# A hybrid decoder layer on eight cores: two turns of the token mixer moved from TensorE to SyncE's transposing transfers

## The edit

The turned output rows of all 16 tiles come from a transposing transfer that SyncE issues (SBUF to SBUF) straight into `ocatT`. The normed rows of tiles 8 to 15 are turned the same way, tile by tile, straight into `hTs`; VectorE then scales and shifts them there in place, eight operations for two tiles. The buffers' waits follow: the norm of tile t (10 and up) waits for the transfer of tile t-2, and step `x0` of tile t for the transfer of tile t-3. The first two reloads of `x` for the MLP stage take a place in SyncE's planned order. The plan is computed anew from the changed blocks, so the order of other blocks can change too.

```diff
-PE_MARKS += ["s1", "pr", "s3", "o", "tro"]
+PE_MARKS += ["s1", "pr", "s3", "o"]
-ACT_MARKS += ["vn", "Sb", "sq", "oc"]
+ACT_MARKS += ["vn", "Sb", "sq"]
@@ plan()
-        return [(e, "ht", 2 * g + a, 0, 1) for e in ("act", "dve") for a in range(2)]
+        return [(e, "ht", 2 * g + a, 0, 1) for e in (("act", "dve") if g < 2 else ("dve",)) for a in range(2)]
-        if t >= 4:
+        if t >= 10:
+            before = before + [("sp", "ht", t - 2, 0, 0)]
+        elif t >= 4:
             before = before + [("pe", "ht", t // 2 - 1, 0, 1)]
-    for p in range(NT // 2):
+    for p in range(4):
...
+    for t in range(8, NT):
+        late = [("dve", "ada", 11, 0, 0)] if t >= 12 else []
+        P.add("sp", ("ht", t, 0, 0), 0.6, -800, behind=[("act", "ln", t, 0, 2)] + late, listed=prior("sp", "ht", t, 0, 0, 8), extra=3.0)
+    for p in range(4, NT // 2):
+        u = 12 * (p // 2 - 1) + 4 * (p % 2) + 5
+        P.add("dve", ("ht", p, 0, 1), 1.2, u, behind=[("sp", "ht", 2 * p + a, 0, 0) for a in range(2)], listed=prior("dve", "ht", p, 0, 1))
@@ output projection, delta rule
-            P.add("pe", ("op", t, nh, 0), 0.855, u, behind=[("act", "dn", t, 0, "oc"), ...
+            P.add("pe", ("op", t, nh, 0), 0.855, u, behind=[("sp", "dn", t, 0, "oc"), ...
-        dn("pe", "x0", 0.23, [("dve", "W0")], [("pe", "dn", t - NSET, 0, "tro")] if t >= NSET else [], takes=["x0"])
+        dn("pe", "x0", 0.23, [("dve", "W0")], takes=["x0"])
+        if t >= NSET:
+            also(("pe", "dn", t, 0, "x0"), [("sp", "dn", t - NSET, 0, "oc")])
-        dn("pe", "tro", 0.24, [("dve", "onz")])
-        dn("act", "oc", 0.48, [("pe", "tro")])
+        dn("sp", "oc", 0.6, [("dve", "onz")])
+        P.blocks[("sp", "dn", t, 0, "oc")] = P.blocks[("sp", "dn", t, 0, "oc")][:7] + (3.0,)
@@ pe_program
-                    elif step == "tro":
-                        pe_at.wait_ge(*dve_mark(t, "onz"))
-                        t_free(T0_USE, T0_USE.index(("dn", t)), True)
-                        for hs in heads():
-                            i = pe.transpose(ptbs[0][:, hs], B.on[:, hs], ident)
-                        i.then_inc(inc, 1)
@@ act_program
-                    elif step == "oc":
-                        act_at.wait_ge(*pe_mark(t, "tro"))
-                        act.copy(out=ocatT[:, 0:4, t * 128:(t + 1) * 128], in_=v4(ptbs[0][:, 0:512])).then_inc(inc, 1)
@@ dve_program
+                    if idx >= 4:
+                        for a in range(2):
+                            row_landed(dve_at, 2 * idx + a)
+                        for kc in range(8):
+                            rows = hTs[g][:, kc, idx % 2 * 256:(idx % 2 + 1) * 256]
+                            dve.tensor_scalar(out=rows, in0=rows, scalar1=modc[:, 0, kc:kc + 1], scalar2=modc[:, 1, kc:kc + 1], op0=ALU.mult, op1=ALU.add).then_inc(hT_dve, 1)
+                        continue
@@ sp_program
+                elif kind == "ht":
+                    sp_at.wait_ge(ln_row, idx + 1)
+                    if idx >= 12:
+                        sp_at.wait_ge(ada_dve, ada_after[11])
+                    sp.dma_start_transpose(out=hTs[idx // 4][:, :, idx % 4 * 128:(idx % 4 + 1) * 128], in_=xn_of(idx)).then_inc(row_turned[idx % 2], 16)
+                elif kind == "xb":
+                    sp_at.wait_ge(ln_row, NT)
+                    for t in range(NT - 2, NT):
+                        row_landed(sp_at, t)
+                    sp.dma_start(out=XB[idx], in_=x_d[idx * 128:(idx + 1) * 128, :]).then_inc(xb_in[idx], 16)
+                elif kind == "dn":
+                    sp_at.wait_ge(*dve_mark(idx, "onz"))
+                    sp.dma_start_transpose(out=ocatT[:, 0:4, idx * 128:(idx + 1) * 128], in_=DNS[idx % NSET].on).then_inc(o_turned[idx % (2 * NSET)], 16)
```

More of the change, by code:

```diff
@@ L200, in plan @@
         P.add("act", ("ln", t, 0, 2), 1.06, u, behind=[("pool", "ln", t, 0, 1)], listed=prior("act", "ln", t, 0, 2))
-    for p in range(NT // 2):
+    for p in range(4):
         u = 12 * (p // 2 - 1) + 4 * (p % 2) + 5 if p >= 2 else -10 + p
         own = [("t0", ("ht", p)), ("t1", ("ht", p))] if p != 1 else []
[L205 to L208, removed]
+        P.add("pe", ("ht", p, 0, 1), 0.96 if p != 1 else MODULATED - 24.0, u, behind=[("act", "ln", 2 * p + a, 0, 2) for a in range(2)], listed=prior("pe", "ht", p, 0, 1), takes=own)
+        P.add("act", ("ht", p, 0, 1), 1.96, u, behind=[("pe", "ht", p, 0, 1)], listed=prior("act", "ht", p, 0, 1), gives=own[:1], least=MODULATED if p < 2 else 0.0)
+        P.add("dve", ("ht", p, 0, 1), 1.36, u, behind=[("pe", "ht", p, 0, 1)], listed=prior("dve", "ht", p, 0, 1), gives=own[1:], least=MODULATED if p < 2 else 0.0)
+    for t in range(8, NT):
[4 more added lines that the diff above has]
+        P.add("dve", ("ht", p, 0, 1), 1.2, u, behind=[("sp", "ht", 2 * p + a, 0, 0) for a in range(2)], listed=prior("dve", "ht", p, 0, 1))
     def last_of(g, m, eng):
@@ L297, in plan @@
             order = [("pe", "op", t, 0, 1)] if nh else [("pe", "op", t - 1, 1, 1)] if t else []
-            P.add("pe", ("op", t, nh, 0), 0.855, u, behind=[("act", "dn", t, 0, "oc"), ("dve", "op", 0, 0, 0)] + [("dve", "sc", t // 4 * 4 + c, 2, 2) for c in range(4)], listed=order, takes=ring)
+            P.add("pe", ("op", t, nh, 0), 0.855, u, behind=[("sp", "dn", t, 0, "oc"), ("dve", "op", 0, 0, 0)] + [("dve", "sc", t // 4 * 4 + c, 2, 2) for c in range(4)], listed=order, takes=ring)
             P.add("pe", ("op", t, nh, 1), 0.855, u - 0.5, listed=[("pe", "op", t, nh, 0)])
@@ L306, in plan @@
         g = t // GT
-        spot = {"pe": None, "act": None, "dve": None, "pool": None}
+        spot = {"pe": None, "act": None, "dve": None, "pool": None, "sp": None}
         def dn(eng, m, busy, behind=(), listed=(), takes=(), gives=()):
@@ L316, in dn @@
                 at[1].append(("t1", ("tr" if m == "kdec" else "tv", t)))
[L317 to L320, removed]
             chain = [spot[eng]] if spot[eng] else []
@@ L384, in plan @@
         u = -500 + t
+        P.add("sp", ("xb", t, 0, 0), 0.6, u, behind=[("act", "ln", NT - 1, 0, 2)] + [("sp", "ht", t2, 0, 0) for t2 in range(NT - 2, NT)], listed=prior("sp", "xb", t, 0, 0), extra=5.0)
         P.add("dve", ("lnb", t, 0, 0), 0.1, u, behind=[("act", "op", t, 1, 2), ("dve", "op", t, 1, 3)] + [("pe", "ssq", NT - 1, 0, 1)], listed=prior("dve", "lnb", t, 0, 3))
         P.add("pool", ("lnb", t, 0, 1), 0.95, u, behind=[("dve", "lnb", t, 0, 0)], listed=prior("pool", "lnb", t, 0, 5))
-        P.add("dve", ("lnb", t, 0, 2), 1.5, u, behind=[("pool", "lnb", t, 0, 1), ("act", "ln", NT - 1, 0, 2), ("pe", "ht", NT // 2 - 1, 0, 1)], listed=[("dve", "lnb", t, 0, 0)])
+        P.add("dve", ("lnb", t, 0, 2), 1.5, u, behind=[("pool", "lnb", t, 0, 1), ("sp", "xb", t, 0, 0)], listed=[("dve", "lnb", t, 0, 0)])
         P.add("dve", ("lnb", t, 0, 3), 1.5, u, behind=[("dve", "lnb", t, 0, 2)])
@@ L447 @@
         RING_DONE[(_kind, _idx, _part)] = 5 + len(RING_DONE)
-    if (_kind == "ht" and _idx != 1) or (_kind == "lnb" and _idx == 0) or (_kind == "dn" and _step == "tro"):
+    if (_kind == "ht" and _idx != 1) or (_kind == "lnb" and _idx == 0):
         T0_USE.append((_kind, _idx))
@@ L671, in build_program @@
         hT_dve = sem("hT_dve")
+        row_turned = [sem("row_turned%d" % i) for i in range(2)]
+        o_turned = [sem("o_turned%d" % i) for i in range(2 * NSET)]
         halo_set = sem("halo_set")
@@ L790, in acc_free, with o_landed, row_landed @@
                 eng.wait_ge(sc_dve, j + 1)
+        def o_landed(eng, t):
+            eng.wait_ge(o_turned[t % (2 * NSET)], 16 * (t // (2 * NSET) + 1))
+        def row_landed(eng, t):
+            eng.wait_ge(row_turned[t % 2], 16 * (t // 2 - 3))
         def old_group(eng, g, m):
@@ L840, in t_free @@
                     pe_at.wait_ge(hT_act if act_side else hT_dve, 4 * (j + 1))
-                elif was == "dn":
-                    pe_at.wait_ge(*act_mark(j, "oc"))
                 elif was in ("tr", "tv"):
@@ L889, in pe_program @@
                 elif kind == "gates":
-                    pe_at.wait_ge(hT_act, 8 * (idx + 1))
-                    pe_at.wait_ge(hT_dve, 8 * (idx + 1))
+                    pe_at.wait_ge(hT_act, 8 * min(idx + 1, 2))
+                    pe_at.wait_ge(hT_dve, 8 * (idx + 1) + 8 * max(idx - 1, 0))
                     if idx == 0:
@@ L920, in pe_program @@
                             pe_at.wait_ge(wout_rdy, 2)
-                        pe_at.wait_ge(*act_mark(idx, "oc"))
+                        o_landed(pe_at, idx)
                         pe_at.wait_ge(sc_dve, 4 * (idx // GT + 1))
@@ L995, in pe_program @@
                         pe_at.wait_ge(*dve_mark(t, "W0"))
+                        if t >= NSET:
+                            o_landed(pe_at, t - NSET)
                         ps = bank("x0")
@@ L1094, in pe_program @@
                         for t2 in range(NT - NSET, NT):
-                            pe_at.wait_ge(*act_mark(t2, "oc"))
```

(12 more changed lines are left out.)

## The computation

```python
for l in range(DEPTH):                       # DEPTH = 1, SEQ = 2048, D = 1024, D_FF = 4096
    mod = (c_act @ w_ada[l] + b_ada[l])[:, None, :]
    sh_m, sc_m, g_m, sh_f, sc_f, g_f = jnp.split(mod, 6, axis=-1)
    h = rmsnorm(x, pre_mix_norm_w[l]) * (1.0 + sc_m) + sh_m
    y = token_mixer(h, ...)
    x = x + g_m * rmsnorm(y, post_mix_norm_w[l])
    h = rmsnorm(x, pre_ffn_norm_w[l]) * (1.0 + sc_f) + sh_f
    y = jnp.square(jax.nn.relu(h @ w_ff1[l])) @ w_ff2[l]
    x = x + g_f * rmsnorm(y, post_ffn_norm_w[l])

def token_mixer(h, ...):
    qkv, z, a, b, s_b, s_c, s_h = jnp.split(h @ w_in, SPLIT_OFFSETS, axis=-1)
    qkv = silu(causal_depthwise_conv(qkv, dn_conv_w))      # width 4; 4 heads x 128
    q, k, v = ...; q, k = l2norm(q), l2norm(k)
    g = -exp(dn_a_log) * softplus(a + dn_dt_bias); beta = sigmoid(b)
    o = gated_delta_rule_chunked(q, k, v, g, beta)
    o_dn = rmsnorm(o, dn_norm_w) * silu(z)
    y_sc = s_b * causal_depthwise_conv(s_c * s_h, sc_conv_w)   # width 3
    return jnp.concatenate([o_dn, y_sc], axis=-1) @ w_out
```

## Baseline

| quantity | value |
|---|---|
| time, median of 3 runs (lowest, highest) | 956.69 us (955.51, 957.1) |
| the profiled execution: its own time, its span | 954.93 us, 953.4 us |
| spans of the eight cores | 946.0 to 953.4 us |
| busy, share of the span: TensorE, VectorE, ScalarE, GpSimd | 89%, 59%, 50%, 21% |
| the chain that ended last: TensorE, VectorE, DMA, ScalarE | 74%, 7%, 6%, 5% |
| transfers of `x`, 512 KB, issued by SyncE: median time to landing | 4.6 us |
| ScalarE's copy of turned output rows (L1276): number, median | 16, 586 ns |

### One profiled run, no edit

One profiled execution on the slowest core, in us unless ns is written; L12 is line 12 of the kernel. 1 busy time (PEld: TensorE's weight loads), 2 busy tenths in 40 slices (PEclk: granted clock), 3 DMA queues, 4 the chain that ended last, 5 costly groups with the idle time before them and its releaser, 6 DMA issues.

```text
span 953.4 us, 20614 instructions; the slowest of 8 cores (946.0 to 953.4 us)
## 1 busy us (share of the span) xinstructions
PE 845.8 (89%) x6882; PEld 540.7 (57%) x6976; DVE 558.5 (59%) x1030; ACT 474.6 (50%) x1116; POOL 203.9 (21%) x465
## 2 busy tenths in 40 slices
PE   0377858898999988999999999999999999999996
PEld 0234535565555544655466666766766766666763
DVE  1169859899999898887433353442535334353412
ACT  1469856876688867667532324323332332324311
POOL 6044422444242343233200000000100000000000
PEclk9999988999999999999999999999999999999999
DMA  8999874242025433059695020100202001020101
GB/s 173 153 204 201 150 112 89 53 83 46 24 29 95 80 46 45 2 79 157 105 183 100 1 89 1 67 24 1 89 2 89 2 23 67 2 89 1 46 1 45
DMA packets 42391, 67.84 MB, mean 71 GB/s; under 512 B 4016, under 2 KB 29744, under 8 KB 42288
## 3 DMA queue, kind: packets, MB, share of 16 engines
q0 software_dynamic: 32352, 38.82, 27.9%
q1 hardware_dynamic: 9936, 27.70, 8.8%
HBM read 96.93 MB, written 8.39 MB: 110 GB/s over the span
## 4 chain that ended last, share of the span: by engine, by line
PE 74%; DVE 7%; issue 6%; DMA 6%; ACT 5%; POOL 1%; another core or an unknown queue 0%; DVEq 0%; ACTq 0%; POOLq 0%; SPq 0%
PE pb L1087 24%; PE pb L1116 21%; PE pb L914 15%; PE pb L926 5%; DMA arena<-w_in 5%; DMA arena<-w_post 1%; ACT arena L1141 1%; DVE arena L1399 1%; PE pb L1027 1%; PE pb L1017 1%; PE pb L970 1%; DVE arena L1484 1%; PE ptb L858 1%; PE pb L1008 1%; DVE arena L1406 1%
## 5 line engine op out<-in xcount | busy, mean ns | idle before, releaser
L1087 PE MATMUL pb<-arena 128*128 128x256 bf16 x2048 | 228.6, 273 | 6.5 <-ACT arena L1141 4.7
L914 PE MATMUL pb<-arena 128*128 128x512 bf16 x844 | 218.9, 390 | 14.8 <-DMA arena<-w_in 6.8
L1087 PEld LDWEIGHTS pb<-arena 128*128 128x128 bf16 x2048 | 199.8, 98 | 38.2 <-issue 10.2
L1116 PE MATMUL pb<-arena 128*128 128x512 bf16 x977 | 218.2, 379 | 1.6
L1288 ACT ACTIVATE arena<-pb 128x512 f32<-128x512 f32 x128 | 76.5, 597 | 244.0 <-PE pb L1087 226.1
L1529 DVE TENSOR_TENSOR arena<-arena 128x512 bf16<-128x512 f32 x128 | 87.4, 691 | 156.6 <-ACT arena L1288 156.6
L1116 PEld LDWEIGHTS pb<-arena 128*128 128x128 bf16 x1008 | 98.0, 98 | 109.0
L914 PEld LDWEIGHTS pb<-arena 128*128 128x128 bf16 x896 | 80.2, 100 | 86.9 <-issue 23.7
L1579 POOL TENSOR_SCALAR arena<-arena 128x1 f32<-128x1 f32 x64 | 14.3, 224 | 464.2 <-DVE arena L1537 190.5
L1399 DVE SCALAR_TENSOR_TENSOR arena<-arena 128x512 f32<-128x512 f32 x144 | 104.8, 750 | 13.5 <-ACT arena L1180 10.8
L926 PE MATMUL pb<-arena 128*128 128x512 bf16 x248 | 58.0, 379 | 2.0 <-DVE arena L1425 1.4
(11 more groups left out here) (174 smaller groups left out, 1154.1 us busy)
## 6 DMA issues: line engine op xcount, KB each, us to landing
arena<-x SPq DMA_DIRECT2D x32, 512.0 KB, 4.6
arena<-w_ff POOLq DMA_DIRECT2D x16, 1024.0 KB, 17.2
arena<-w_ada POOLq DMA_DIRECT2D x12, 1024.0 KB, 17.7
out<-arena SPq DMA_DIRECT2D x15, 512.0 KB, 2.8
arena<-w_in POOLq DMA_DIRECT2D x7, 1024.0 KB, 71.9
arena<-w_out POOLq DMA_DIRECT2D x2, 1024.0 KB, 14.3
arena<-b_ada SPq DMA_DIRECT2D x4, 256.0 KB, 7.3
arena<-w_post SPq DMA_DIRECT2D x2, 256.0 KB, 12.6
```

The costliest lines, as they stand in the source:

```text
L914: i = pe.matmul(ps, lhsT=lhsT, rhs=rhs, start=(kc == 0), stop=(kc == 7))
L1087: i = pe.matmul(pbanks[n % 2][:, j * 256:(j + 1) * 256], lhsT=w[:, kc, c0:c0 + 128], rhs=yT[:, kc, g * 256:(g + 1) * 256], start=(kc == 0) ...
L1116: i = pe.matmul(pbanks[2 + 2 * t + nh], lhsT=hidT[b % 2][:, f, t * 128:(t + 1) * 128], rhs=ff2_s[:, fc, nh * 512:(nh + 1) * 512], start=(f ...
```

## Timing with the edit

Change in run time: +2.2%.

The changed kernel took 979.86 us (median of 4 runs, 971.1 to 981.95) against 956.73 us before: a ratio of 1.0215, 95% interval 1.0152 to 1.0278. On a second chip, where the experiments ran, it took 972.41 us (970.64 to 976.38) against 956.66, a ratio of 1.0157 (1.0139 to 1.0175). It is slower by 16 to 23 us.

The account below looks back on a forecast made before the run. TensorE and VectorE, close to full, bound the token mixer. 1.5 us in full, half of 5.2, perhaps 1 from ScalarE's shorter chains, less about 1 for later landings, give 4 us off 956.7: 952.7 us, range 946.5 to 960.

Parts of the forecast that it names:

- What bounds the mixer is TensorE and VectorE, close to full.: Token mixer, 230 to 330 us: TensorE busy 95.84 of 100 us, VectorE 94.41; any gain needs an earlier mixer end.
- Removed from TensorE: 6.7 us behind 230 us, of which 1.5 count in full and half of the rest.: Turned rows in the mixer: 1.5 us after 385 us count in full, half of the 5.2 from 230 to 385.
- VectorE hardly changes, 5.4 us become 5 to 8.: Mixer's normed rows: four groups of 1.36 us go, 32 SBUF operations come, estimated at 0.15 to 0.25 us each.
- Later landings take back about 1 us; the landing is mostly hidden.: Mixer transfers: later landings cost about 1 us; behind the last turned rows TensorE still has 18.29 us of projection.
- The way to the other side: Mixer's last group: transfers bring normed rows of tiles 12 to 15 late; two 4.6 us delays, no gain, 966 us.

## Looking back

### Why the prediction was wrong

It forecast 952.7 us, 4 us faster, in a range of 946.5 to 960, with 0.28 for slower by over 0.2%. The kernel is slower by 16 to 23 us.

**The main cause.** It is the move of the normed rows of tiles 8 to 15: with these rows back on TensorE and the output rows on transfers the kernel took 957.29 us against 956.66 before; with the normed rows alone on transfers it took 975.37. The traces show them landing late beside weight loads while the engines, which work in a fixed order, stand still. The projections called gates, one for each group of four tiles, serve as marks here. On a core without the long low clock (core 7, MLP begun at 502.7 us; on the slowest core before at 488.0), 9 us of the extra time lie between the gates of the third and the fourth group (122.5 us for 113.3): there two 1 MB loads of w_out start 0.6 us after the transfers of tiles 12 and 13 are released, tile 12 lands after 4.6 us, tile 13 only after 11.9 (4.7 and 13.3 on core 2), and VectorE waits 7.4 us for it (8.9 on core 2). With w_out loaded only behind all the rows these transfers landed in 3.3 and 3.1 us, the wait was gone, and the stage took 109.3 us, though 7.7 of these 13 us were TensorE's work moved behind it. Another 5 us lie a stage earlier (114.3 us for 109.0), where tiles 8 to 11 are turned among the last loads of w_in and w_ada.

How much of the 16 to 23 us each late landing is worth stays open. No run that took one of them away gained more than 2 us: with w_out held back until tiles 12 and 13 had landed the kernel took 970.68 us, with w_out behind all the rows 974.8, with tiles 8 to 11 back on TensorE 977.54, the last two in a new order of work and on a chip where the kernel before took 958.7. The loss is gone only with all the normed rows back on TensorE, which changes the order too. How it divides between the late landings and the order that the plan took with these transfers is not shown.

The stretch from the second group's gates to the MLP shows in what form the loss comes (start:end, length, busy time and number of instructions of TensorE, its weight loads, VectorE, ScalarE and GpSimd, then TensorE's granted clock, DMA share, GB/s). The rows are the kernel before, core 7 of the changed kernel, the same on the second chip (slowest core), and with w_out behind all the rows:

```profile
88.40:488.00 399.60, 357.68 (x3370) 212.55 (x3429) 339.12 (x644) 287.58 (x770) 137.57 (x302) 0.97 0.48 79
87.60:502.70 415.10, 361.50 (x3300) 209.51 (x3300) 341.04 (x660) 273.39 (x738) 138.74 (x302) 0.95 0.58 89
87.30:509.50 422.20, 367.56 (x3300) 213.24 (x3301) 341.27 (x660) 272.73 (x738) 133.51 (x302) 0.94 0.55 84
93.00:510.20 417.20, 365.13 (x3301) 210.87 (x3302) 342.93 (x660) 272.43 (x738) 135.43 (x302) 0.95 0.52 82
```

TensorE is idle 53.6 us on core 7 and 54.6 on the second chip where it was idle 41.9, and busy 4 and 10 us longer for 129 fewer weight loads, at a mean granted clock of 0.95 and 0.94 for 0.97. A standstill also costs time behind it: on core 7 TensorE ran nothing from about 290 to 298 us, and then worked at 0.50 (1.2 GHz):

```profile
299.00:303.00 4.00, 4.00 (x18) 2.56 (x18) 3.20 (x6) 0.77 (x2) 1.17 (x2) 0.50 1.12 241
```

**The earlier stage.** The DMA view of the changed kernel from 100 to 112 us, where tile 8 is turned:

```profile
arena<-x SPq DMA_DIRECT2D x1, 512.0 KB, 14.2
arena<-arena SPq DMA_TRANSPOSE x1, 12.1
```

The `x` load of tile 10, issued right behind a transposing transfer, took 14.2 us; before, the load in the same stretch took 7.8. ScalarE waited 4.4 us for it, and TensorE, in its first gap of that stage, was busy 5.19 of 10 us (stretch view, slowest core; before, 8.20):

```profile
110.00:120.00 10.00, 5.19 (x52) 2.58 (x49) 7.49 (x13) 5.07 (x10) 1.94 (x5) 1.00 1.20 158
```

With tiles 8 to 11 back on TensorE this stage took 104.3 us, with 41 matmuls fewer in it.

**"What bounds the mixer is TensorE and VectorE, close to full."** Right. It is also why a stall would hurt fully, which is argued: neither engine has much room to catch up.

**"Removed from TensorE: 6.7 us behind 230 us, of which 1.5 count in full and half of the rest."** This step failed in its own right. The output rows' part, 4.6 of these 6.7 us, was removed alone, with 9.4 us of ScalarE's copies, and the time didn't move (1.0014, interval 0.9982 to 1.0047), where this way of counting gives 3 us for it. From 230 to 330 us VectorE was still busy 95.17 of 100 us beside TensorE's 92.26. That VectorE is the reason is not shown, as the order of work changed with it: the fourth gates came 6.3 us earlier than before, and the stage behind them, with 80 more matmuls in it, took 5.5 us longer.

**"VectorE hardly changes, 5.4 us become 5 to 8."** Nearly right: a group of eight operations is 2.14 us where four were 1.36, so 5.4 became 8.6, or 0.27 us for each operation where 0.15 to 0.25 were estimated. One operation of 256 columns between SBUF buffers takes 336 ns where from PSUM it took 400. The Trainium skill ("VectorE: DVE Perf Modes", section "The TRN2 errata — SBUF-src ops pay a fixed extra latency per instruction") says that operations that read SBUF carry a fixed extra cost per instruction. No run here shows it apart, as all of these operations have 256 columns.

**"Later landings take back about 1 us; the landing is mostly hidden."** This is the step that failed most. It was read off the end of the mixer alone, where 18.29 us of projection lie behind the last turned rows, and there it holds: the stage behind the fourth gates took 178.3 us for 177.4 before. For the normed rows there is no such backlog, since VectorE scales them in the middle of its order and everything behind waits. Put at about 1 us, the late landings left VectorE waiting 7 to 9 us in one place alone, and moving the normed rows cost 16 us or more in all. The forecast didn't ask what else starts at that moment: the same event, the last modulation vector, lets go both the transfers of tiles 12 and 13 and the loads of w_out.

**The way to the other side** that was named, late normed rows of tiles 12 to 15 beside weight loads, is part of what happened; it was put at two delays of 4.6 us and given too small a chance, and it left out tiles 8 to 11. The 4.6 us was a median over all 32 loads of `x`; before, those issued between 100 and 130 us took 7.8, 3.7 and 8.9 us. The transfers themselves took up to 13.3 us beside w_out and up to 16.5 earlier.

**What the range missed besides.** On the first chip cores 2 and 3 were granted a clock near 0.81 from about 150 to 315 us while TensorE was busy over nine tenths of the time (143.92 of 150 us from 150 to 300 us on core 2); these were the slowest cores, and on core 2 the MLP began at 514.4 us, 11.7 later than on core 7. In the first chip's one run without it (mean clocks of these cores 0.967 and 0.978, where the three others had 0.940 to 0.954) the kernel took 971.1 us. On the second chip no such stretch was seen and it took 972.41 us. Why those two cores stayed at the lower clock is left open.

### What to carry to other kernels

Before moving work from an engine to a transfer, list what else the event that releases it will start: a transfer is priced by its company, and an in-order engine that consumes it passes the delay on to everyone. Read the landing time from transfers with the same company, not from a median over the kernel. Where two engines are both above 90% busy, count nothing for relief of one until a run shows it. And when an edit lets a planner reorder the work, compare what a stage held before comparing how long it took.

### What the runs showed of the hardware

A transposing transfer of 256 KB from SBUF to SBUF lands in 3.0 to 3.4 us without company, of which 1.2 are its issue on SyncE. Of two issued just ahead of two 1 MB weight loads that GpSimd started, the first landed in 4.7 us and the second in 13.3, and the next, issued 9 us later beside these loads, in 10.2. The view of one line in the changed kernel, and in the one with w_out behind all rows (smallest, median, largest of eight):

```profile
DMA to landing us min/median/max: 3.0/8.5/16.5
```

```profile
DMA to landing us min/median/max: 3.0/3.3/14.7
```

The Trainium skill ("DMA: Bandwidth & Descriptors", section "Issuing engines are not separate DMA queues") says that transfers started by SyncE, ScalarE and GpSimd run on the same 16 DMA engines and interleave. The traces agree: moving GpSimd's loads changed the landing of SyncE's second transfer from 13.3 to 3.1 us.

TensorE's granted clock can read a value between 1.2 and 2.4 GHz for long. On core 2 in the first profile it was 0.50 (1.2 GHz) after TensorE had stood still from about 137 to 143 us, read 1.00 at 148 to 150, and then 0.81 in nearly every slice and never more from 152 to 302 us, with TensorE busy 48.70 of 50 us from 240 to 290; after the standstill at 302 to 308 us and some microseconds at 0.50 it came back to 1.00 (2.4 GHz) by 316. On core 7, in the same execution and with TensorE busy 46.49 us, it was 1.00 in that stretch. The stretch of both cores:

```profile
240.00:290.00 50.00, 48.70 (x376) 27.17 (x377) 42.23 (x80) 30.70 (x83) 14.32 (x37) 0.81 0.11 23
```

```profile
240.00:290.00 50.00, 46.49 (x413) 26.92 (x410) 43.27 (x84) 35.41 (x98) 16.14 (x40) 1.00 0.24 36
```

The transposing transfers also come in small packets: 24 of them added about 17,000 packets of under 512 bytes to SyncE's queue.
